# Sending for the last gate and up weights of a mixture of experts ahead of the last three down matrices

**Profiler page.** One profiled execution on the slowest core, in us unless ns is written; L12 is line 12 of the kernel. 1 busy time (PEld: TensorE's weight loads), 2 busy tenths in 40 slices (PEclk: granted clock), 3 DMA queues, 4 the chain that ended last, 5 costly groups with the idle time before them and its releaser, 6 DMA issues.

```text
span 693.4 us, 9440 instructions
## 1 busy us (share of the span) xinstructions
PE 615.2 (89%) x3448; PEld 297.0 (43%) x3448; DVE 188.6 (27%) x706; ACT 172.6 (25%) x451; POOL 13.0 (2%) x27
## 2 busy tenths in 40 slices
PE   6999998999977859599899899999999695789995
PEld 3444466454423314144425666465244141344431
DVE  2312257134111111121123656142212121111222
ACT  3011166334111000111015576164101110101113
POOL 3000000000000000000000200000000000000000
PEclk9999999999999879799999999999999898979999
DMA  9696573519999999999999992635899999999993
GB/s 316 208 407 247 190 294 128 237 52 396 380 422 418 421 422 420 422 421 421 418 364 227 421 379 78 243 148 216 263 419 405 414 422 422 422 422 417 420 404 147
DMA packets 67067, 230.42 MB, mean 332 GB/s; under 512 B 25296, under 2 KB 25296, under 8 KB 45904
## 3 DMA queue, kind: packets, MB, share of 16 engines
q1 hardware_dynamic: 66208, 229.74, 84.2%
q10 hardware_dynamic: 816, 0.11, 0.1%
HBM read 228.78 MB, written 1.05 MB: 331 GB/s over the span
## 4 chain that ended last, share of the span: by engine, by line
PE 59%; DMA 30%; SPq 3%; ACT 3%; DVE 2%; issue 2%; ACTq 0%; DVEq 0%
DMA weights<-in_moe_w_down 21%; PE ps L956 11%; PE ps L648 8%; PE ps L747 8%; PE ps L934 7%; DMA xs<-in_moe_w_down 6%; PE ps L920 4%; PE ps L962 4%; DMA weights<-in_ev_w_in 2%; PE ps L668 2%; SPq L384 2%; PE ps L696 2%; PE ps L837 2%; PE ps L695 1%; PE ps L625 1%
## 5 line engine op out<-in xcount | busy, mean ns | idle before, releaser
L934 PE MATMUL ps<-weights,scr 128*32 128x512 f32 x1088 | 120.3, 594 | 3.8 <-DMA weights<-in_moe_w_up 3.8
L956 PE MATMUL ps<-weights,scr 128*32 128x512 f32 x480 | 78.1, 690 | 45.0 <-DMA weights<-in_moe_w_down 30.2
L648 PE MATMUL ps<-weights,room 128*128 128x512 f32 x160 | 71.8, 605 | 1.5 <-DVE room L1356 0.8
L920 PEld LDWEIGHTS ps<-scr,vh 128*128 128x128 f32 x544 | 63.1, 192 | 9.5 <-issue 6.1
L934 PEld LDWEIGHTS ps<-weights,scr 128*32 128x32 f32 x1088 | 33.8, 110 | 77.0 <-issue 75.2
L962 PE MATMUL ps<-scr 128*128 128x512 f32 x136 | 63.4, 607 | 2.7 <-DVE scr L1592 1.6
L920 PE MATMUL ps<-scr,vh 128*128 128x128 f32 x544 | 63.9, 276 | 1.4 <-DVE scr L1555 0.8
L747 PE MATMUL ps<-weights,room 128*128 128x512 f32 x128 | 59.3, 594 | 0.0
L956 PEld LDWEIGHTS ps<-weights,scr 128*32 128x32 f32 x480 | 16.0, 121 | 83.9 <-issue 76.7
L648 PEld LDWEIGHTS ps<-weights,room 128*128 128x128 f32 x160 | 30.5, 194 | 38.2 <-issue 35.8
L1221 ACT ACTIVATE scr<-ps,gcol 128x128 f32<-128x128 f32 x68 | 19.4, 368 | 94.6 <-PE ps L920 94.6
(11 more groups left out here) (226 smaller groups left out, 623.9 us busy)
## 6 DMA issues: line engine op xcount, KB each, us to landing
weights<-in_moe_w_gate SPq DMA_DIRECT2D x56, 1024.0 KB, 15.1
weights<-in_moe_w_up SPq DMA_DIRECT2D x56, 1024.0 KB, 16.8
weights<-in_moe_w_down SPq DMA_DIRECT2D x48, 1024.0 KB, 17.1
weights<-in_ev_w_in SPq DMA_DIRECT2D x5, 2048.0 KB, 11.5
weights<-in_moe_w_down SPq DMA_DIRECT2D x16, 512.0 KB, 15.4
weights<-in_ev_w_out SPq DMA_DIRECT2D x2, 2048.0 KB, 7.7
xs<-in_moe_w_down SPq DMA_DIRECT2D x4, 1024.0 KB, 16.9
weights<-in_moe_w_gate SPq DMA_DIRECT2D x16, 256.0 KB, 6.2
```

Of the source, the lines that this page charges most:

```text
L648: m = mm(ps[4 + i % 4][:, :], hT[:, c, P * t:P * t + P], w[n % 2][:, c, :], start=(c == 0), stop=(c == C - 1), skip_group_check=True)
L920: m = mm(ps[4 + c // 4][:, P * (c % 4):P * (c % 4) + P], hp[:, t, P * c:P * c + P], pick[:, t].rearrange("p e s -> p (e s)"), start=(t == ...
L934: m = mm(ps[6][SLOTS * e:SLOTS * e + SLOTS, :], xgT[:, c, SLOTS * e:SLOTS * e + SLOTS], w_gu[:, GU_AT[half][e // 2], e % 2, :, c, :], star ...
L956: m = mm(ps[4 + n][SLOTS * e:SLOTS * e + SLOTS, :], hidT[:, c, SLOTS * e:SLOTS * e + SLOTS], dn[e][c][n], start=(c == 0), stop=(c == FC - 1))
```

**Old kernel.**

- time, median of 3: 696.07 us
- the profiled execution: 695.12 us, span 693.4 us
- TensorE busy: 615.2 us (89%)
- DMA: 230.42 MB, mean 332 GB/s
- DMA rate, 620 to 630 us: 423 GB/s
- TensorE waits for DMA of down matrices, 480 to 690 us: 14.6 us in 3 waits, and 5.7 us in one
- granted clock, 606 to 608 us: 0.50
- granted clock, 620 to 680 us: 1.00

**Computes.**

```python
def hier_moe(h, w_group, b_group, w_expert, b_expert, w_gate, w_up, w_down):
    ...                       # gates: N x 32, two non-zero entries per token
    def expert_step(acc, params):
        wg, wu, wd, ge = params            # 1024x256, 1024x256, 256x1024
        hh = jax.nn.silu(t @ wg) * (t @ wu)
        return acc + ge[:, None].astype(t.dtype) * (hh @ wd), None
    out, _ = lax.scan(expert_step, jnp.zeros_like(t), (w_gate, w_up, w_down, gates.T))
```

**Patch.** SyncE's order at the end of a layer becomes gate/up 5, down 4, gate/up 6, gate/up 7, down 5, down 6, down 7. Down 6 and down 7 both arrive by column halves, each into a place that gate/up 6 has left. TensorE's order becomes gate/up 4, gate/up 5, down 4, gate/up 6, gate/up 7, down 5, down 6, down 7. The hidden values of quarts 4 and 6 are kept in `xs`, those of 5 and 7 in `room`. The first loads of layer 1 wait for the down stages of quarts 5, 6 and 7 separately. A few semaphores are merged, and VectorE's loop over pairs of quarts is written out.

```diff
-        LAST_KEPT_AT, LAST_DN_AT = 0, 1
+        SPLIT_DN_AT = {QUARTS - 2: 0, QUARTS - 1: 1}
...
-                for q in range(4, QUARTS):
+                for q in range(4, QUARTS - 2):
...
-                sp.wait_ge(a_done[l], jobs_before(l, QUARTS - 1))
-                load_last_down(l, QUARTS - 1)
+                through = [jobs_before(l, q + 1) for q in range(QUARTS - 4, QUARTS - 1)]
+                for q in (QUARTS - 2, QUARTS - 1):
+                    sp.wait_ge(a_done[l], through[q - QUARTS + 2])
+                    load_gu(l, q, 0, q % 2)
+                    load_gu(l, q, 1, q % 2)
+                sp.wait_ge(b_done[l], through[0])
+                load_down(l, QUARTS - 3)
+                sp.wait_ge(a_done[l], through[2])
+                load_down_split(l, QUARTS - 2)
+                load_down_split(l, QUARTS - 1)
...
+            sp.wait_ge(b_done[0], jobs_before(0, QUARTS - 1))
             load_gu(1, 0, 0, 0)
+            sp.wait_ge(b_done[0], jobs_before(0, QUARTS))
             load_gu(1, 0, 1, 0)
...
-            def down_combine_last(l, job):
-
+            def down_combine_split(l, q, job):
+
+                dn = dn_at(SPLIT_DN_AT[q])
                 pe.wait_ge(hidT_sb[l], job + 1)
-                pe.wait_ge(dn_loaded[LAST % 2], downs_landed(l, LAST))
-                down(l, dn_at(LAST_DN_AT), 0)
+                pe.wait_ge(dn_split[q][0], 16 * LANES * (l + 1))
+                down(l, dn, 0)
                 transpose_pick(l, job)
                 pe.wait_ge(comb_sb[l], job + 1)
                 pe.wait_ge(y_a[l], job + 1)
                 combine(l, 0)
-                pe.wait_ge(dn_last, 16 * 4 * (l + 1))
-                down(l, dn_at(LAST_DN_AT), 1)
+                pe.wait_ge(dn_split[q][1], 16 * LANES * (l + 1))
+                down(l, dn, 1)
                 pe.wait_ge(y_d[l], job + 1)
                 combine(l, 1)
 
             def last_quarts(l, gen):
 
+                first4, end4 = jobs_of(pe, l, LAST - 3)
+                with pe.Fori(first4, end4) as job:
+                    gather_gate_up(l, LAST - 3, 0, gen - 16 * 4, job)
                 first5, end5 = jobs_of(pe, l, LAST - 2)
                 with pe.Fori(first5, end5) as job:
                     gather_gate_up(l, LAST - 2, 1, gen - 16 * 4, job)
+                with pe.Fori(first4, end4) as job:
+                    down_combine(l, LAST - 3, job)
                 first6, end6 = jobs_of(pe, l, LAST - 1)
                 with pe.Fori(first6, end6) as job:
                     gather_gate_up(l, LAST - 1, 0, gen, job)
-                with pe.Fori(first5, end5) as job:
-                    down_combine(l, LAST - 2, job)
                 first7, end7 = jobs_of(pe, l, LAST)
                 with pe.Fori(first7, end7) as job:
                     gather_gate_up(l, LAST, 1, gen, job)
+                keep_clock(2, 5)
+                with pe.Fori(first5, end5) as job:
+                    down_combine(l, LAST - 2, job)
                 with pe.Fori(first6, end6) as job:
-                    down_combine(l, LAST - 1, job)
+                    down_combine_split(l, LAST - 1, job)
                 with pe.Fori(first7, end7) as job:
-                    down_combine_last(l, job)
+                    down_combine_split(l, LAST, job)
```

More of the change, by code:

```diff
@@ L127, in trunk @@
         hidT_kept = room[:, 0:2 * P * KEPT].rearrange("p (r n) -> p r n", r=KEPT)
-        last_kept = weights[:, LAST_KEPT_AT, 0:MAX_ROUNDS * 2 * P].rearrange("p (r n) -> p r n", r=MAX_ROUNDS)
+        other_kept = xs[:, :, :].rearrange("p t (k n) -> p (t k) n", n=2 * P)
+        assert other_kept.shape[1] == MAX_ROUNDS
         hidT = scr[:, 1280:1536].rearrange("p (c s) -> p c s", c=FC)
@@ L212, in trunk @@
         dn_loaded = [sem("down_loaded_even"), sem("down_loaded_odd")]
-        dn_last = sem("last_down_right_half")
+        dn_split = {q: [sem(f"down_{q}_{h}_half") for h in ("left", "right")] for q in SPLIT_DN_AT}
         gain_loaded, wr_loaded, wr_ready = sem("gain_loaded"), sem("wr_loaded"), sem("wr_ready")
         early_loaded = sem("early_loaded")
-        consts, kzero, ident_made = sem("consts"), sem("kzero"), sem("ident_made")
+        consts = sem("consts")
+        IDENT_MADE, KEYS_ZEROED, ALL_CONSTS = 1, 2, 3
         pool_step = sem("pool_step")
@@ L237, in trunk @@
         oT_evac = sem("oT_evac")
-        sso_ready, mso_ready, rso_ready = sem("sso_ready"), sem("mso_ready"), sem("rso_ready")
-        on_ready, onT_ready, lam_sum, lam_exp = sem("on_ready"), sem("onT_ready"), sem("lam_sum"), sem("lam_exp")
+        sso_ready, rso_ready = sem("sso_ready"), sem("rso_ready")
+        lambda_then_squares = sem("lambda_sums_then_mean_squares")
+        on_ready, onT_ready, lam_exp = sem("on_ready"), sem("onT_ready"), sem("lam_exp")
         wo_ready = sem("wo_ready")
@@ L356, in downs_landed @@
         def downs_landed(l, q):
-            of = [[sum(64 if at == ROOM else 32 for at in DN_HALVES[i]) if i < QUARTS - 1 else 64
-                   for i in range(n, QUARTS, 2)] for n in range(2)]
+            of = [[sum(64 if at == ROOM else 32 for at in DN_HALVES[i]) for i in range(n, QUARTS - 2, 2)] for n in range(2)]
             return l * sum(of[q % 2]) + sum(of[q % 2][:q // 2 + 1])
@@ L407, in load_down, with load_down_split @@
                     load_down_half(l, q, h)
-            def load_last_down(l, q):
-                for n, landed in enumerate((dn_loaded[1], dn_last)):
+            def load_down_split(l, q):
+                for n, landed in enumerate(dn_split[q]):
                     for e in range(LANES):
-                        sp.dma_start(w_dn[:, LAST_DN_AT, e, :, 512 * n:512 * n + 512],
+                        sp.dma_start(w_dn[:, SPLIT_DN_AT[q], e, :, 512 * n:512 * n + 512],
                                      down_dram[l, q * LANES + e, :, :, 512 * n:512 * n + 512]).then_inc(landed, 16)
@@ L518, in _ @@
                 load_stream(1, wq_rope[:, c].rearrange("p (h d) -> p h d", h=NH1), w_q[c, :, :, NOPE:QH])
-            sp.wait_ge(b_done[0], jobs_before(0, QUARTS))
+            sp.wait_ge(b_done[0], jobs_before(0, QUARTS - 2))
             w_kv = od_w_kv_up[0].rearrange("p (h k d) -> p k h d", h=NH1, k=2)
@@ L556, in _ @@
                                  pattern=[[-1, P]], channel_multiplier=1))
-            g.nop().then_inc(ident_made, 1)
+            g.nop().then_inc(consts, 1)
             then(g.memset(kP0[64:128, :, 0, :], 0.0))
             then(g.memset(kP0[0:64, :, 1, :], 0.0))
-            g.nop().then_inc(kzero, 1)
+            g.nop().then_inc(consts, 1)
             def make_mask():
@@ L1047, in experts @@
                 first_quart(l, gen0)
-                for q in range(1, LAST - 2):
+                for q in range(1, LAST - 3):
                     quart(l, q, q % 2, gen0 + q // 2 * GEN)
@@ L1052, in _ @@
             pe.wait_ge(x_loaded[0], 16)
-            pe.wait_ge(ident_made, 1)
+            pe.wait_ge(consts, IDENT_MADE)
             project0()
@@ L1111, in project0 @@
                         else:
-                            act.wait_ge(kzero, 1)
+                            act.wait_ge(consts, KEYS_ZEROED)
                             nc.scalar.copy(kP0[0:64, b0:b0 + 4, 0, P * t:P * t + P], src[0:64])
@@ L1239, in last_quarts, with slot_up, slot_down @@
             def last_quarts(l):
+                first4, end4 = jobs_of(act, l, QUARTS - 4)
+                with act.Fori(first4, end4) as job:
+                    gathered_and_hidden(l, job, slot_of(job, MAX_ROUNDS), other_kept)
                 first5, end5 = jobs_of(act, l, QUARTS - 3)
                 with act.Fori(first5, end5) as job:
-                    gathered_and_hidden(l, job, slot_of(job))
+                    gathered_and_hidden(l, job, slot_up(job, first5))
+                with act.Fori(first4, end4) as job:
+                    down_out(l, job, slot_of(job, MAX_ROUNDS), other_kept)
                 first6, end6 = jobs_of(act, l, QUARTS - 2)
                 with act.Fori(first6, end6) as job:
-                    gathered_and_hidden(l, job, slot_of(job))
-                with act.Fori(first5, end5) as job:
-                    down_out(l, job, slot_of(job))
+                    gathered_and_hidden(l, job, slot_of(job, MAX_ROUNDS), other_kept)
                 first7, end7 = jobs_of(act, l, QUARTS - 1)
                 with act.Fori(first7, end7) as job:
-                    gathered_and_hidden(l, job, slot_of(job, MAX_ROUNDS), last_kept)
+                    gathered_and_hidden(l, job, slot_down(job, first7))
+                with act.Fori(first5, end5) as job:
+                    down_out(l, job, slot_up(job, first5))
                 with act.Fori(first6, end6) as job:
-                    down_out(l, job, slot_of(job))
+                    down_out(l, job, slot_of(job, MAX_ROUNDS), other_kept)
                 with act.Fori(first7, end7) as job:
-                    down_out(l, job, slot_of(job, MAX_ROUNDS), last_kept)
```

(33 more changed lines are left out.)

**Predicted.** TensorE's chain after the last gate/up landing was taken to bound each layer: 649.4 + 9.84 + 2.4 + 7.7 + 9.3 + 4.7 = 683.3 us against 681.69, +1.6 us per layer. Forecast 699.2 us, range 694.0 to 701.5.

**After the run.** New time over old: 1.0077, so slower.

The changed kernel takes 700.95 us, the median of 6 runs (700.2 to 704.26), against 696.07 us for the kernel before in the same comparison (6 runs, 694.19 to 697.62). The ratio is 1.0077, with a 95% interval of 1.0054 to 1.0101: slower by 4.9 us. Measured once more on another occasion it was 702.06 us against 694.92 us, ratio 1.009 (1.005 to 1.0129).

What follows compares the result with a forecast made beforehand.

Steps and rivals of the forecast that it cites:

- a chain of TensorE's own work from the landing of gate/up 7 on: End of each layer: TensorE's work after that landing ends at 683.3 us instead of 681.69, +1.6 us per layer; slower 0.60.
- The low clock: Products of gate/up 7: 6.5 us of idle before them lets the granted clock fall to 0.50, 2.4 us lost per layer.
- the 9.84 us from the products to the next down stage: Layer end: time counted from the products of the last gate/up, landing at 649.4 us, to the next down stage.
- The longer split stage: Down 6, now split: its stage takes 9.3 us like the last one instead of 7.7.
- 0.9 us more of stream for the halves: Down 6 on the DMA stream: its pieces travel at 389 GB/s; the stream still ends first, at about 681.1 us.
- The other side: Clock stays up or gather spreads: each layer ends at the stream's limit, 0.6 us earlier, 694.9 us; faster 0.22.
- Layer 0's delay passes on: End of layer 0: same pattern as layer 1, +1.6 us, and its delay passes on through attention.
- earlier loads for layer 1 buy nothing: Start of layer 1's loads: starting them earlier gains nothing, since nothing waits for them.
- A later end of the weight stream: Layer end, rival in the experiments: the stream ends later because down 6 also travels in halves; no chance given.

**Why the prediction was right, and the term that it left out.**

**The main cause.** The change brings the last gate/up weights 10 us earlier and pays for it with a longer TensorE chain behind them. Two things in that chain made the kernel slower: a low clock behind the new wait, and fillers placed where they delay the next stage. TensorE idles 6.2 us ahead of the last gate/up products, the granted clock falls to 0.50 in that gap, and the 64 products take 9.87 us (layer 0) and 8.46 us (layer 1) instead of 7.07; the two idle-filling products that the change places behind them (the fillers) add 1.2 and 1.3 us. With seven such products inside the gap and without those two, everything else of the change kept, the kernel took 694.47 us against 694.92 us for the kernel before and 702.06 us for the changed kernel. In the first traces 4.2 us of the loss are low clock and 2.5 us fillers, 6.7 us together; the rest of the change is a gain of 1.4 us, which leaves 5.3 us. Taken out one at a time, the runs fit these shares only roughly: without the two fillers the kernel was still 3.5 us over the kernel before, and with the seven products in the gap 3.2 us. In the second of these the trace shows the clock cured and a wait for a down matrix in an earlier stage that is 3.0 us longer, whose cause is open. The clock cured and down 6 whole, with the two fillers kept, was not run.

**Slower, by a chain of TensorE's own work from the landing of gate/up 7 on: right.** The forecast was 699.2 us in a range of 694.0 to 701.5; it was 700.95 us. The landing was put 69.7 us after down 3 in layer 1, and the products started after 69.68 us. No stage of TensorE behind them waited for DMA.

**The low clock: right in kind, and about right in total.** A gap like that ahead of a down stage had cost 2.4 us before the change, and that was carried over to the last gate/up products of each layer, 4.8 us. It was 2.80 and 1.39 us in the first profile and 2.14 and 2.73 us in a second one of the same kernel. So the total was near, and the price in a single layer differed by up to twice. The Trainium skill says in "TensorE: Matmul & The Clock Gate", section "What's actually happening", that "the default state is throttled, and activity releases the throttle"; the traces agree: the clock is 1.00 until TensorE idles and 0.50 before the products begin, and it comes back to 1.00 while they run.

**The fillers behind gate/up 7: left out of the sum.** The diff adds two such products ahead of down 5, and the prediction had no term for them. It took the 9.84 us from the products to the next down stage over from the old kernel, where that path was a wait for copies and a landing. The fillers lengthened it by 1.22 and 1.33 us. Taken out alone, they gave back 1.0 and 1.3 us. That is more than the 1.8 us by which the forecast was too low; the low clock, which in that profile cost 4.2 us and not 4.8, made up for part of it, so the total came closer than its terms.

**The longer split stage: 1.6 us forecast, 1.67 us measured.** With down 6 sent for whole the stage was 7.70 us again and the ratio to before 1.0042 instead of 1.0077. But the split is a cost only while TensorE is late. With clock and fillers cured, a whole down 6 started 90.07 us after down 3, behind a wait for its landing, and a split one after 87.26 us. The prediction also counted 0.9 us more of stream for the halves; its own rates, 4.19 MB at 420 and at 389 GB/s, give 0.8 us, and no stage of the changed kernel waited for it.

**The other side, 694.9 us if the clock stays up: not by that condition alone.** With the clock kept at 1.00 by seven products in the gap and nothing else altered, the kernel was still slower than before, 698.12 us against 694.89 (1.0044, interval 1.0016 to 1.0072). Only with the two fillers taken out as well did it reach 694.47 us. That this is close to 694.9 is in part luck: the forecast meant 1.2 us less than the kernel before, and beside it that kernel took 694.92 us, so the difference was 0.45 us. The two ends of layers gained 1.2 us in its trace, which is within the scatter of the runs; it is a tie.

**Layer 0's delay passes on; earlier loads for layer 1 buy nothing.** Between the ends of the two layers the first pair of profiles differs by 0.6 us (218.23 against 217.65 us from the last right half of layer 0 to down 3 of layer 1), so the delay of layer 0 passed on. Over the eight profiles of all kernels that distance varies from 215.87 to 219.16 us without an order that follows the edits. No run altered the earlier loads by themselves, so that they buy nothing is not contradicted, but not shown either.

**A later end of the weight stream is out as the cause.** The pieces of down 6 did travel at 386 GB/s, but in the changed kernel no stage behind gate/up 7 waited for them, and with the stream untouched and only the gap filled the two stretches became 5.55 us shorter, 4.2 us of it in the last gate/up products.

**What to carry to other kernels.**

When a reorder moves a wait, ask what follows the wait. The same idle of 6 to 7 us can cost more in front of products from which TensorE's chain runs without a wait to the end than in front of a stage with another wait behind it, which takes up the delay. Products that fill a gap belong inside the gap, not behind it. In a stream that never pauses, a reorder can bring nothing in earlier than the bytes ahead of it allow. Compute for each stage the landing and the work behind it, in both orders, and the larger of these sums is the end. Here, with the losses cured, both orders took the same from down 3 to the end to within 1 us in each layer, so little but the losses of the new one could show.

**What the runs showed of the hardware that was not expected.**

- The length of an idle does not say what it costs. In the changed kernel 6.16 us of idle led to products of 9.87 us and 6.26 us to 8.46 us; in its second profile 6.25 us led to 9.80 us. An idle of 3.46 us ahead of gate/up 6 left 8.77 us in that profile, one of 2.84 us in the first left 7.07 us, and one of 2.33 us ahead of down 6, in the kernel with the clock cured, the fillers out and down 6 whole, left 3.26 us for its left products instead of 1.92 us. The Trainium skill says in "TensorE: Matmul & The Clock Gate", section "What's actually happening", that the number of slow products at the start of a kernel differs from run to run; these rows show the same behind gaps in its middle.
- What does go with the cost is when in the idle the clock fell. Worked out from the mean granted clock of 2 us stretches, an estimate, it fell 4.0 us ahead of the products that took 8.46 us, 2.5 us ahead of those of 9.21, 1.3 ahead of those of 9.80 and 1.1 ahead of those of 9.87. In the two shorter idles with a loss it was still 1.00 all through the idle and fell some 0.3 to 0.4 us after the next products had begun (the stretches before have 1.00; the one in which the products begin has 0.72 for those of 8.77 us and 0.73 for those of 3.26 us). What sets the moment of the fall is not shown.
- Down pieces by column halves came at 383 to 393 GB/s in 2 us stretches, whole matrices at about 420, at a DMA share of 1.0 or just above in both, 8% apart.
- Parts of the kernel that no edit touches moved by up to 6 us from profile to profile: the span outside the two stretches was 485.2 us in one kernel and 491.3 us in another. With such a scatter a ratio of 1.004, 3 us, needs the stages of the trace beside it.
